# Delta rule: the transfers of rows of decays, of queries' decays and of betas move from GpSimd's queue to SyncE's

## The diff under test

Both functions leave GpSimd's program for SyncE's, at the same places in the common list. Their semaphores are paired with others, since one semaphore is given by one engine only.

```diff
--- before.py
+++ after.py
@@ -47,7 +47,7 @@
               inv2="rinv", ln2="ln", inv3="rinv", var2="xq", rboth="xq", wpair="xq")
 SHARED["fixed"] = "gexp"
 SHARED.update(osum="u", own="u", urow="u", ux="u", unit="u", own_bb="tb0")
-SHARED.update(rows0="row0", rows1="row1", beta0="row2", beta1="row3", rows_out="g_out0", ecum="ba")
+SHARED.update(rows0="gj0", rows1="gj1", beta0="fs0", beta1="fs1", rows_out="g_out0", ecum="ba")
 SHARED.update(dot="eq", rw="eq", rsum="eq", row_add="eq", list="eq", xt_mm="tk", row_tr="tk", xt="gexp", rgelu="gexp",
               x_in0="gj0", x_in2="gj1", lq="fs0", nd="fs1", x_in1="spill0", x_in3="spill1", ab="eq", abf="eq", cand="eq", if_f="eq", picked="eq", top_c="eq")
 
@@ -3548,27 +3548,6 @@
                 for n in range(4):
                     po.wait_ge(f"spill{n}", 4 * AHEAD - 4 + n)
 
-            def rows_in(p, g):
-                m = 3 * p + g
-                name = f"rows{m % 2}"
-                if p < 2:
-                    po.wait_ge("dup", 3, 1)
-                    po.wait_ge("nbe", 0)
-                    po.wait_ge("rows_out", 2)
-                else:
-                    po.wait_ge("so", p - 2, 3 * g + 2)
-                if m > 1:
-                    po.wait_ge(name, (m - 2) // 3, (m - 2) % 3, 1)
-                for i, x in enumerate((DD.at[p], QE.at[p])):
-                    po.dma(three(x, g), scratch3[i, 3 * g:3 * g + 3, 2 * p:2 * p + 2, :].rearrange(
-                        "c h i -> c (h i)").partition_broadcast(128)).then_inc(name, p, g, i)
-
-            def beta_in(p, g):
-                b = clear(po, SQ, ("beta", p, g))[:, 0:384]
-                po.wait_ge("rows_out", 2)
-                po.dma(b.rearrange("p (c x) -> p c x", c=3), scratch3[2, 3 * g:3 * g + 3, 2 * p:2 * p + 2, :].rearrange(
-                    "c h i -> c (h i)").partition_broadcast(128)).then_inc(f"beta{SQ.slot['beta', p, g]}", p, g)
-
             def gdn_dup(n):
                 if n == 2:
                     po.wait_ge("cum", 0)
@@ -3666,7 +3645,7 @@
 
             program(po, dict(
                 fence=fence, constants=constants, split=split, att_bias=att_bias, row=row,
-                rows_in=rows_in, beta_in=beta_in, gdn_dup=gdn_dup, gdn_zero=gdn_zero, keys_twice=keys_twice, queries=queries, own_blocks=own_blocks, own_spread=own_spread, times_z=times_z,
+                gdn_dup=gdn_dup, gdn_zero=gdn_zero, keys_twice=keys_twice, queries=queries, own_blocks=own_blocks, own_spread=own_spread, times_z=times_z,
                 ml_dup=ml_dup, ml_zero=ml_zero, ml_decay=ml_decay))
 
 
@@ -3703,7 +3682,28 @@
                 sp.dma(LQ, X["lq"].rearrange("p (k t) -> p k t", k=4)).then_inc("lq", 0)
                 sp.dma(ND, X["negdist"][:, :]).then_inc("nd", 0)
 
-            program(sp, dict(x_load=x_load, lam_load=lam_load, send=send, g_load=g_load, fetch=fetch, store=store))
+            def rows_in(p, g):
+                m = 3 * p + g
+                name = f"rows{m % 2}"
+                if p < 2:
+                    sp.wait_ge("dup", 3, 1)
+                    sp.wait_ge("nbe", 0)
+                    sp.wait_ge("rows_out", 2)
+                else:
+                    sp.wait_ge("so", p - 2, 3 * g + 2)
+                if m > 1:
+                    sp.wait_ge(name, (m - 2) // 3, (m - 2) % 3, 1)
+                for i, x in enumerate((DD.at[p], QE.at[p])):
+                    sp.dma(three(x, g), scratch3[i, 3 * g:3 * g + 3, 2 * p:2 * p + 2, :].rearrange(
+                        "c h i -> c (h i)").partition_broadcast(128)).then_inc(name, p, g, i)
+
+            def beta_in(p, g):
+                b = clear(sp, SQ, ("beta", p, g))[:, 0:384]
+                sp.wait_ge("rows_out", 2)
+                sp.dma(b.rearrange("p (c x) -> p c x", c=3), scratch3[2, 3 * g:3 * g + 3, 2 * p:2 * p + 2, :].rearrange(
+                    "c h i -> c (h i)").partition_broadcast(128)).then_inc(f"beta{SQ.slot['beta', p, g]}", p, g)
+
+            program(sp, dict(rows_in=rows_in, beta_in=beta_in, x_load=x_load, lam_load=lam_load, send=send, g_load=g_load, fetch=fetch, store=store))
 
         programs = dict(sp=sp_program, pe=pe_program, dv=dv_program, ac=ac_program, po=po_program)
         for name, write in programs.items():
```

## The program it belongs to

```python
cum = jnp.cumsum(g, axis=-1)
decay = jnp.exp(jnp.where(causal, cum[..., :, None] - cum[..., None, :], -jnp.inf))
k_beta = k * beta[..., None]
a = jnp.where(strict, jnp.einsum('bhnid,bhnjd->bhnij', k_beta, k) * decay, 0.0)
...
sol = lax.linalg.triangular_solve(a + eye, rhs, left_side=True, lower=True, unit_diagonal=True)
attn = jnp.einsum('bhnid,bhnjd->bhnij', q, k) * decay
q_dec = q * jnp.exp(cum)[..., None]
...
def step(state, xs):
    u_c, w_c, q_c, k_c, attn_c, last_c = xs
    v_new = u_c - jnp.einsum('bhck,bhkv->bhcv', w_c, state)
    o = jnp.einsum('bhck,bhkv->bhcv', q_c, state) + jnp.einsum('bhij,bhjv->bhiv', attn_c, v_new)
    state = state * last_c[..., None, None] + jnp.einsum('bhck,bhcv->bhkv', k_c, v_new)
    return state, o
```

## The kernel as it stood

| | before |
|---|---|
| time, median of 3 (us) | 3838.91 (3837.24 to 3839.7) |
| time of the profiled execution: its span (us) | 3834.2 |
| TensorE matmul busy | 3581.5 us, 93% |
| VectorE busy | 2430.1 us, 63% |
| ScalarE busy | 1605.4 us, 42% |
| GpSimd busy | 770.3 us, 20% |
| queue q0, software_dynamic | 42048 packets, 150.49 MB, 13.9% |
| queue q1, hardware_dynamic | 99792 packets, 341.22 MB, 26.4% |

### Its profile

How to read it: one execution, slowest core, us unless ns; L and a number is a source line. 1 busy time by engine, 2 the same in 40 slices (tenths; PEclk the granted TensorE clock), 3 DMA queues, 4 the chain that set the end, 5 groups by cost and what they waited for, 6 DMA issues and landing times. The chain is left out here.

```text
span 3834.2 us, 59037 instructions
## 1 busy us (share of the span) xinstructions
PE 3581.5 (93%) x23765; PEld 3332.1 (87%) x23765; DVE 2430.1 (63%) x4833; ACT 1605.4 (42%) x3007; POOL 770.3 (20%) x658
## 2 busy tenths in 40 slices
PE   7999999999999999999878889988899999989999
PEld 5767879999899999999777888877799989979999
DVE  6664349997768888888676676665643433455242
ACT  4555334337863333333444444442432335454141
POOL 0000004775443333342122222221000011010000
PEclk9999999999999999999888999998899999989999
DMA  3122224777889898989252333331222212112221
GB/s 121 61 67 72 90 81 146 238 241 246 257 292 338 319 346 322 337 320 333 59 74 52 63 63 62 59 63 34 67 89 94 93 35 71 63 56 83 94 94 61
DMA packets 208144, 542.17 MB, mean 141 GB/s; under 512 B 18664, under 2 KB 92904, under 8 KB 207872
## 3 DMA queue, kind: packets, MB, share of 16 engines
q1 hardware_dynamic: 99792, 341.22, 26.4%
q0 software_dynamic: 42048, 150.49, 13.9%
q10 hardware_dynamic: 66032, 46.68, 3.9%
HBM read 492.08 MB, written 46.25 MB: 140 GB/s over the span
## 5 line engine op out<-in xcount | busy, mean ns | idle before, releaser
L107 PE MATMUL bank<-Xh,wh 128*128 128x256 f32 (+3 forms) x3656 | 1208.2, 330 | 46.5 <-DVE Xl L134 21.5
L107 PE MATMUL bank<-Xl,wh 128*128 128x256 f32 (+3 forms) x3656 | 1152.0, 315 | 0.0
L107 PE MATMUL bank<-Xh,wl 128*128 128x256 f32 (+3 forms) x3656 | 1151.4, 315 | 0.0
L128 ACT ACTIVATE wh<-raw 128x1024 fp32r<-128x1024 f32 (+1 forms) x632 | 588.0, 953 | 665.3 <-PE bank L107 551.3
L134 DVE TENSOR_TENSOR wl<-raw,wh 128x1024 fp32r<-128x1024 f32 (+1 forms) x539 | 576.5, 1088 | 417.6 <-ACT wh L128 413.8
L107 PEld LDWEIGHTS bank<-Xh,wh 128*128 128x128 f32 x3656 | 705.4, 193 | 115.7 <-issue 70.0
L107 PEld LDWEIGHTS bank<-Xl,wh 128*128 128x128 f32 x3656 | 706.2, 193 | 17.0 <-issue 0.8
L107 PEld LDWEIGHTS bank<-Xh,wl 128*128 128x128 f32 x3656 | 703.9, 193 | 19.6
L134 DVE TENSOR_TENSOR H<-H,bank 128x256 f32<-128x256 f32 (+3 forms) x394 | 183.7, 470 | 337.4 <-PE bank L107 335.9
L107 PE MATMUL bank<-aah,wh 128*128 128x384 f32 x1024 | 350.3, 342 | 12.7 <-DVE wl L134 10.9
L107 PE MATMUL bank<-aal,wh 128*128 128x384 f32 x1024 | 348.1, 340 | 0.0
(11 more groups left out here) (352 smaller groups left out, 5945.4 us busy)
## 6 DMA issues: line engine op xcount, KB each, us to landing
raw<-in_u SPq DMA_DIRECT2D x128, 512.0 KB
raw<-in_v SPq DMA_DIRECT2D x128, 512.0 KB
raw<-in_up SPq DMA_DIRECT2D x64, 512.0 KB, 3.8
raw<-in_down SPq DMA_DIRECT2D x64, 512.0 KB, 3.4
scratch<-gb ACTq DMA_DIRECT2D x12, 2048.0 KB
gj<-scratch SPq DMA_DIRECT2D x32, 768.0 KB
raw<-in_w_gdn SPq DMA_DIRECT2D x48, 512.0 KB
raw<-in_w_att SPq DMA_DIRECT2D x36, 512.0 KB
```

The lines of the kernel that those rows point to most:

```text
L107: return Issued(self, self.q and self.q.matmul(out, l, r, start=start, stop=stop), 1)
L128: return Issued(self, self.q.activation(out, in_, func, **kw), 1)
```

## A guess before measuring

The prediction took TensorE, about 88% busy in the delta rule, as the bound, with its waits to be won. It took 17 us for betas and 5 for the clock, 22 off 3838.9, giving 3817 us, range 3800 to 3834.

## Measured

New time over old: 0.9932, so faster.

| | before | after |
|---|---|---|
| time, median (us) | 3838.07 (3833.36 to 3839.7, 4 runs) | 3810.1 (3803.74 to 3815.91, 4 runs) |
| ratio after to before, 95% interval | | 0.9932 (0.9918 to 0.9946) |
| span of the profiled execution (us) | 3834.2 | 3812.1 |
| TensorE busy, idle (span less busy) (us) | 3581.5, 252.7 | 3572.6, 239.5 |

The change saves 28.0 us by the medians, 22.1 us in the profiled executions. The page of the kernel after shows the span, the busy times and the two queues, of which q1 now carries the 72 transfers.

What follows compares the result with a forecast made beforehand.

Steps and rivals of the forecast that it cites:

- The third beta of a pair: Delta rule: VectorE's third product starts 3.06 us late; SyncE's asking takes 2.5 us off each of seven pairs, 17 us.
- Moving the other transfers, and freeing GpSimd: Delta rule: most of 72 transfers are asked for early and GpSimd mostly waits, so its freed 0.8 us each gives nothing.
- Shorter waits of TensorE: After TensorE's wait for the scan's first state: part of the 1.2 GHz dips goes, up to 2 us each, 5 in all.
- SyncE has time: Delta rule: SyncE waits 703.7 us for raw buffers; late slabs, 3 us more in each of eight pairs, would give 3863 us.

## Afterwards

### Why the prediction was right in its time, and where it was wrong

The forecast was 3817 us, 22 us less; measured were 3810.1, 28.0 less. **The main cause is two delays of VectorE in the delta rule, taken out of most of its head pairs: 1.4 us of waiting for the third of a pair's three transfers of betas, and 1.8 us in a product that GpSimd's products held up. A pair went from 98.79 to 95.55 us.** Over four such pairs the kernel took 12.4 us less, 11.1 of them idle time of TensorE. The forecast had the first and missed the second.

- *The third beta of a pair is the one transfer that is waited for; earlier asking and a quicker queue take 2.5 us off each of seven pairs, 17 us.* The mechanism was right, and this term of the sum was too large. The transfer was asked for 0.93 us sooner after its buffer came free, but from asking to use it still took 4.47 us against 4.92, so that each pair gained 1.4 us, and VectorE's waits for betas fell from 23.6 to 14.5 us, 9.1 in all. The Trainium skill, "DMA: Bandwidth & Descriptors", section Specifications, gives a first-byte latency of about 1 us for GpSimd's queue and 0.6 for SyncE's. By that, as an estimate, the landing is 0.4 us sooner; the trace has 0.45. But the asking instruction alone is 0.42 us shorter (0.80 us on GpSimd, 0.38 on SyncE), so that the trace doesn't show the latency apart. With the betas alone moved the kernel took 13 us less, and the waits for betas fell by 10.3.
- *Moving the other transfers, and freeing GpSimd, gives nothing, since GpSimd mostly waits.* This step failed. GpSimd's waiting was itself the harm: it waited for the scan before it asked for the next rows of decays, and its products of queries and decays stood behind that wait. So they ran just when VectorE scaled the next pair's keys, and two VectorE products that take 0.78 us took 2.59. With the rows of decays alone moved the kernel took 8 us less (ratio 0.9981, interval 0.9969 to 0.9992), though VectorE waited for betas as before. With nothing moved and only GpSimd's products put ahead of that wait, it took 13 us less (ratio 0.997, 0.9958 to 0.9981), and the two products took 0.78 us though GpSimd still asked for all its DMAs. Five pairs at 1.81 us are 9 us.
- *Shorter waits of TensorE bring some of its low clock back, 5 us.* This was not so where it was placed: after TensorE's wait for the scan's first state, 3.41 us instead of 4.84, the granted clock is 0.50 as before, the level of 1.2 GHz. Over the whole kernel TensorE was busy 8.9 us less for the same 23765 matmuls, 8.3 of them behind the delta rule's pairs, in code that the change doesn't touch, at a mean clock of 0.97 against 0.96. Whether the change brings this is open. With the same transfers moved and GpSimd's products held back, that later stretch took 1261.6 us, as before (1261.7), and not 1253.7. The mean granted clock of the whole kernel was 0.969 to 0.974 in the four runs after and 0.963 to 0.968 in 17 runs before; among those 17 the five at 0.965 or less took 3836.8 to 3843.2 us, and five of the six at 0.968 took 3831.1 to 3833.8.
- *SyncE has time; the danger is that it is held and asks for weight slabs too late.* SyncE did have time: it waited 89.5 us for the scan where it had waited for buffers, 513.0 us of waiting for buffers are left of 703.7, and TensorE waited for a slab once in the delta rule, for 0.2 us. But the lateness that was feared for slabs befell rows of decays, once: they stood behind a slab whose buffer was not free, were asked for at 2080.26 us where GpSimd had asked at 2077.32, and VectorE waited 5.45 us for them instead of 1.94. That pair took 100.4 us instead of 98.4.

The sum of what was found is 9.1 and 9 us won and 3.5 lost, 14.6 us. In the two profiled executions, 22.1 us apart, 14.2 are won up to the delta rule's last pair, and 8.0 behind it, where the clock was higher. The medians are 5.9 us further apart than these two executions; nothing here says to which part that belongs. So the total came out near by luck: the term of the betas was too large by 8 us, one of 9 us and a loss of 3.5 were missing, and the term of the clock, set at 5, stands against about 8 us at another place.

### What to carry to other kernels

An engine that goes through one list in order hands each of its waits on to all that stands behind it: before calling its idle time harmless, look at what it does right after the wait, and at what the neighbour engine does at that moment. That holds for the engine that takes the transfers over, too: SyncE's wait for a slab's buffer made one group of rows late. Earlier asking wins no more than the wait that is left (3.06 us here) and no more than asking and landing move forward (0.93 and 0.45 us here); read these two from the trace before guessing at a faster queue. Where GpSimd and VectorE both work, compare the lengths of the same instruction in several places: one that takes 0.18 us in one place and 1.98 in another is worth a look at what the other engine does beside it.

### What the runs showed of the hardware

- A VectorE product of two operands was held up by a GpSimd product that began before it. The 128x16 one took 0.17 to 0.18 us alone, and 1.98 us when it began 0.04 us after GpSimd's first of three products in a row of 1.0 us each: it ended when the second of them ended, not the first. Begun 0.02 us ahead of GpSimd, it took 0.17 us, and the next VectorE product 1.51 instead of 0.68. GpSimd's own third product took 1.54 us instead of 1.0 when VectorE came between. The Trainium skill, "SBUF — State Buffer", section "SBUF: two separate sides", says that VectorE with two SBUF inputs and a GpSimd instruction that reads SBUF share a port pair that is held for a whole instruction by whichever starts first. The trace agrees on who waits; that VectorE let two GpSimd products pass is what the measurement adds. It isn't always two: with the betas alone moved, a 528-wide VectorE product that began 0.08 us after GpSimd's first took 1.51 us instead of 0.76, and GpSimd's second waited for it (1.49 us).
- DMAs asked for by GpSimd, 0.76 to 0.81 us each on that engine, did not stretch VectorE's products beside them when GpSimd's products had been put ahead (two 528-wide ones in 1.57 us, as with none). In the kernel before, the second of these two took 1.40 to 1.46 us beside the same askings in each of five pairs, where it takes 0.77 after. In the pair looked at it cost nothing, since the product behind it waited for ScalarE anyway; why it was longer is not shown.
- TensorE's clock differed between kernels that differ in a few us of waiting: over the same 2674 matmuls of four pairs the mean granted clock was 0.95 to 0.98 and the busy time 344.4 to 353.4 us. A difference of some us between two such kernels can't be given to one cause by its time alone; the lengths and gaps of the instructions can.
